# Identity products on TensorE in two waits ahead of the MLP of a diffusion layer

**Profiler page.** One profiled execution on the slowest core, in us unless ns is written; L12 is line 12 of the kernel. 1 busy time (PEld: TensorE's weight loads), 2 busy tenths in 40 slices (PEclk: granted clock), 3 DMA queues, 4 the chain that ended last, 5 costly groups with the idle time before them and its releaser, 6 DMA issues.

```text
span 387.9 us, 4895 instructions; the slowest of 8 cores (380.0 to 387.9 us)
## 1 busy us (share of the span) xinstructions
PE 349.4 (90%) x1972; PEld 278.6 (72%) x1972; DVE 270.9 (70%) x292; ACT 217.8 (56%) x275; POOL 19.4 (5%) x38
## 2 busy tenths in 40 slices
PE   1978988889999999999988999978949999999993
PEld 1966857778888786777756777756738888888882
DVE  3783648579995937827660754579968699987485
ACT  3882437881836143808420821569366998976552
POOL 2000001000110112111111000000000000000000
PEclk9999999989999999999998999989969999999997
DMA  7999999951849499599968626986996999999701
GB/s 212 296 339 346 335 339 338 334 191 45 273 143 272 140 276 314 196 279 312 278 142 269 204 79 232 324 313 232 342 332 216 303 330 350 340 342 344 282 3 54
DMA packets 18631, 99.75 MB, mean 257 GB/s; under 512 B 2208, under 2 KB 2352, under 8 KB 10160
## 3 DMA queue, kind: packets, MB, share of 16 engines
q1 hardware_dynamic: 13536, 82.28, 64.1%
q0 software_dynamic: 4640, 16.79, 14.0%
q10 hardware_dynamic: 432, 0.37, 0.3%
HBM read 98.90 MB, written 0.52 MB: 256 GB/s over the span
## 4 chain that ended last, share of the span: by engine, by line
PE 66%; DMA 16%; DVE 10%; ACT 3%; issue 2%; SPq 2%; DVEq 0%; ACTq 0%
PE ps L1182 20%; PE ps L1184 19%; PE ps L1183 19%; DMA ada_w<-in_ada 7%; DMA mod_w<-in_mod_w 6%; DMA w_raw<-in_w_stream 4%; DVE w_lo L332 3%; PE ps L1349 2%; PE ps L1197 2%; PE ps L1334 2%; SPq L380 1%; ACT w_hi L469 1%; ACT h_raw L492 1%; SPq L383 1%; DVE xh L1107 1%
## 5 line engine op out<-in xcount | busy, mean ns | idle before, releaser
L332 DVE TENSOR_TENSOR w_lo<-w_raw,w_hi 128x2048 fp32r<-128x2048 f32 (+1 forms) x60 | 131.2, 2215 | 18.1 <-ACT w_hi L469 17.7
L469 ACT ACTIVATE w_hi<-w_raw 128x2048 fp32r<-128x2048 f32 x56 | 104.8, 1906 | 22.1 <-DMA w_raw<-in_w_stream 22.0
L1182 PE MATMUL ps<-w_hi,h_hi 128*128 128x512 f32 x208 | 83.9, 404 | 2.1 <-DVE h_lo L743 2.1
L1184 PE MATMUL ps<-w_hi,h_lo 128*128 128x512 f32 x208 | 81.7, 393 | 0.0
L1183 PE MATMUL ps<-w_lo,h_hi 128*128 128x512 f32 x208 | 81.6, 392 | 0.0
L492 ACT ACTIVATE xt<-xt,sh,a 128x128 f32<-128x128 f32 x64 | 25.6, 482 | 62.6 <-DVE xt L762 62.6
L1182 PEld LDWEIGHTS ps<-w_hi,h_hi 128*128 128x128 f32 x208 | 39.6, 190 | 13.5 <-issue 3.2
L1184 PEld LDWEIGHTS ps<-w_hi,h_lo 128*128 128x128 f32 x208 | 39.4, 190 | 8.7
L1183 PEld LDWEIGHTS ps<-w_lo,h_hi 128*128 128x128 f32 x208 | 39.7, 191 | 7.8
L1182 PE MATMUL ps<-w_hi,own_hi 128*128 128x512 f32 x64 | 27.0, 422 | 2.6 <-DVE w_lo L332 2.6
L1182 PE MATMUL ps<-tab_hi,x_hi 128*128 128x256 f32 x64 | 19.4, 304 | 9.1 <-DVE tab_lo L751 9.1
(11 more groups left out here) (214 smaller groups left out, 522.8 us busy)
## 6 DMA issues: line engine op xcount, KB each, us to landing
w_raw<-in_w_stream SPq DMA_DIRECT2D x58, 1024.0 KB, 9.6
ada_w<-in_ada SPq DMA_DIRECT2D x8, 1024.0 KB, 23.8
gate_w<-in_gate_w POOLq DMA_DIRECT2D x16, 512.0 KB, 8.9
mod_w<-in_mod_w POOLq DMA_DIRECT2D x16, 512.0 KB, 7.0
x_all<-in_x SPq DMA_DIRECT2D x8, 512.0 KB, 10.2
xt<-in_xt SPq DMA_DIRECT2D x8, 512.0 KB, 7.8
dft_raw<-in_dft SPq DMA_DIRECT2D x4, 256.0 KB, 10.0
ctx_rows<-in_ctx SPq DMA_DIRECT2D x2, 512.0 KB, 9.3
```

What stands on the lines that cost most here:

```text
L332: engine.tensor_tensor(w_lo[s][:, rows, :], w_raw[s][:, rows, :], w_hi[s][:, rows, :].bitcast(F32), ALU.subtract).then_inc(done, 1)
L469: A(w_hi[s][:], w_raw[s][:], ACT.Copy).then_inc(whi, 1)
L1182: M(dst, lhsT=l_hi, rhs=r_hi, start=first, stop=False, skip_group_check=shared)
L1184: return M(dst, lhsT=l_lo, rhs=r_hi, start=False, stop=last, skip_group_check=shared)
```

**Old kernel.**

| quantity | before |
| --- | --- |
| time, median of 2 runs | 409.01 us (391.39 to 426.63) |
| the profiled execution's own time | 389.74 us |
| its span, slowest core (core 2) | 387.9 us |
| spans of the 8 cores | 380.0 to 387.9 us |
| PE busy | 349.4 us (90%) |
| DVE busy | 270.9 us (70%) |
| ACT busy | 217.8 us (56%) |
| DMA | 99.75 MB, mean 257 GB/s |
| chain that ended last | PE 66%, DMA 16%, DVE 10%, ACT 3% |

**Computes.**

```python
x = x + g1 * y_x                                   # y_x = y @ w_out
h2 = _modulate(_rms_norm(x, norm2_gain[l]), sh2, sc2)
x = x + g2 * _sq_relu_mlp(h2, w_mlp1[l], w_mlp2[l])  # square(relu(h2 @ w1)) @ w2
...
return _rms_norm(x, final_gain)
```

**Patch.** A helper `fill(count)` issues `count` float32 products of the 128x128 identity with itself into bank 6 of PSUM. Twelve of them stand behind the second gate's products, ahead of the wait on `gate_done`, and ten behind the eight transposes of xh, ahead of `up(0)`. No instruction reads the result; the next writer of bank 6 is `turn_hidden(0)`.

```diff
             transposes(RT_BANK, ret, range(4)).then_inc(rT_mm, 1)
 
+            def fill(count):
+
+                for _ in range(count):
+                    M(ps[:, 6, 0:P], lhsT=ident, rhs=ident, start=True, stop=True)
+
             def gate(q, half):
...
             gate(1, 0)
             gate(1, 1)
+            fill(12)
             pe.wait_ge(gate_done, 2)
             for half in range(2):
                 pe.wait_ge(x2hat_done, half + 1)
                 transposes(X2T_BANK[half], xh, range(4 * half, 4 * half + 4)).then_inc(x2T_mm, 1)
+
+            fill(10)
 
             def up(j):
```

**Predicted.** The prediction took a chain over VectorE, ScalarE and TensorE, with two TensorE waits and half clock behind them, as the bound; 1.5 plus 0.4 us saved, 1.9 us in all, gave 388.6 us, range 385.5 to 394.0.

**After the run.** Faster: a run takes 0.69% less time than it did.

The ratio of the time after to the time before is 0.9931, with a 95% interval of 0.9907 to 0.9955: faster by 0.7%, about 2.7 us of 391 us, and well inside 2%.

A forecast was written before the change was run, and what follows sets the result against it.

The forecast's parts named there:

- within 2%: Whole kernel: the time changes by no more than 2% either way; chance 0.92.
- the products fit into the waits: TensorE's two waits, for xh and h_lo: twelve products in 2.8 us and ten in 2.35 us should just fit.
- the first MLP products would run at full pace: Seven products from 288.50 to 291.63 us: 1.6 us in place of 3.13 us if the clock holds, 1.5 us saved.
- the first transposes would save 0.4 us: First four transposes of xh, behind the first wait: 0.44 us in place of twice that, 0.4 us saved.
- the weights would follow: DMA share 0.64 just behind the place, 0.01 at the end, so the weights should keep up; no time given.
- The way to a slower time: Both waits: at a fallen clock twelve take 5.6 us, ten 4.7; first MLP product some 4 us later, kernel about 394 us.

**Why the prediction was right, and one of its terms too small.**

The prediction was 388.6 us, from a gain of 1.9 us, within a range of 385.5 to 394.0 and with "within 2%" as the likeliest outcome. The time fell by 0.7%, about 2.7 us, and its median of 391.19 us lies in the range. The direction and the mechanism held; one term was mis-sized. That the figure lies so near owes something to luck: the sum started from 388.6 + 1.9 = 390.5 us, below the 391 us from which the ratio counts, and the gain was 0.8 us too small; the two errors partly cancel.

The main cause of the gain is TensorE's granted clock. Before, it was at 0.50 to 0.53 of full speed (the 1.2 GHz level) on most cores from the end of the first wait of 3.4 us, and on all of them for the first 3 to 6 us of the MLP; after, it is 1.00 (2.4 GHz) through the same stretch on all eight. The stage from the second gate's products to the last matmul fell from 102.34 to 99.72 us in the mean of the cores. With the 22 products left in place but cut to 32 columns of weights and 2 moving columns, the stage took 102.5 and 102.8 us and the clock fell as before: it is the array at work in the waits that pays, and not the number of instructions. Whether the amount of work counts, or the short idle time that it leaves (0.77 and 0.32 us, against 2.62 and 0.98 us with the small products), was not told apart. The page "TensorE: Matmul & The Clock Gate" of the Trainium skill (Part 1, What's actually happening) says that "the default state is throttled, and activity releases the throttle"; the trace agrees, with products 0.43 us apart behind the waits and 0.23 us apart once they have run for some microseconds.

Point by point:

- That the products fit into the waits and cost nothing on the path: right in the outcome. They were put at 2.8 and 2.35 us and took 2.84 and 2.40 us. The transposes start 5.32 us behind the gate's products both before and after, and 0.77 and 0.32 us of idle time are left. One reading behind this was off: the second wait was read as 286.4 to 288.50, about 2.1 us, into which 2.35 us do not fit. They fit because the transposes take 1.06 us at full clock in place of 1.79, and so the wait is longer: with the twelve products alone it measured 2.55 us.
- That the first MLP products would run at full pace, 1.5 us saved: right for the core it was read from, too small for the kernel. This is the step that was mis-sized. The prediction counted seven products at half pace, read on core 2 alone, the slowest core of the profile, and that core had the shortest stretch at half clock: 3.13 us, against 4.85 to 5.71 us on the other seven. From the first MLP product to the last matmul, core 2 took 92.23 us and the mean of the cores was 93.08; all take 90.79 after. So the term measured 2.29 us in the mean, and 1.44 us on core 2. The metric is the slowest core of each execution, and which core that is changes (core 2 before, core 5 after); so the mean was the better figure to take, and the 2.7 us measured bear it out.
- That the first transposes would save 0.4 us: nearly right. The transposes to the first MLP product fell from 3.94 to 3.61 us in the mean, 0.33 us (0.31 on core 2). Five cores gained 0.47 us and two nothing, because those two had come out of the same wait at full clock before. Together with 2.29 this is the 2.62 us of the stage.
- That the weights would follow: right. TensorE waits 0.8 and 0.3 us in all from the gate's products to the end, and for no DMA.
- The way to a slower time, that the clock falls in spite of the products, which then hold the first MLP product up: it did not happen with both groups, but the mechanism is real. With the ten products alone behind an open first wait, they took 4.30 to 4.41 us on three of twelve cores, mostly at the lower clock, and the first MLP product came 2.2 us late. The twelve are what keeps the ten cheap.

Neither wait alone was the cause. With the twelve alone, all transposes ran at full clock, but six of eight cores fell to half clock in the MLP after a second wait of 2.55 us; the stage fell by 1.11 us. With the ten alone it fell by 1.57 us.

**What to carry to other kernels.**

Where a wait of a few microseconds stands ahead of a long run of matmuls, look at the granted clock behind it and count the products that run at half pace, on every core: that count, times what one loses (here 0.43 - 0.23 = 0.20 us), is about the most that keeping the clock up can give. Products that nobody reads cost nothing on the path here, as they ended inside the waits at full clock; let them end with some tenths of a microsecond to spare, fill all neighbouring waits of the chain together, and check that the instruction behind them starts when it did. On several cores take the mean over the cores, not the slowest core of one trace.

**What the runs showed of the hardware.**

With the first wait filled and a second one of 2.55 us open, the clock fell on six of eight cores. Ahead of that wait stood 0.78 us of idle time and 1.07 us of transposes; what these did to the clock is not told apart. The clock can also fall late. With the twelve products alone, core 0 came out of that wait at full clock and fell in the midst of uninterrupted products, some 1.5 us on. Its timeline:

```profile
286.87 0.50 PE L1182 MATMUL ps<-w_hi,h_hi 128*128 128x512 f32 x1 [2.56 <-DVE h_lo L743]
287.21 0.40 PE L1183 MATMUL ps<-w_lo,h_hi 128*128 128x512 f32 x1
...
288.13 0.46 PE L1184 MATMUL ps<-w_hi,h_lo 128*128 128x512 f32 x1
288.40 0.63 PE L1182 MATMUL ps<-w_hi,h_hi 128*128 128x512 f32 x1
...
291.38 0.56 PE L1183 MATMUL ps<-w_lo,h_hi 128*128 128x512 f32 x1
291.78 0.39 PE L1184 MATMUL ps<-w_hi,h_lo 128*128 128x512 f32 x1
```

The starts are 0.23 us apart up to 288.13, 0.43 from 288.40 to 291.38, and 0.23 again from 291.78: a slow product need not stand right behind a wait.

Cores with the same program and the same waits came out differently: before the change, two of eight were at full clock after the open first wait of 3.4 us, and the steps at half clock in the MLP numbered 6 to 12. The Trainium skill, "TensorE: Matmul & The Clock Gate", Part 1, says that the count of slow products is "run-variable" and tells of one kernel with "6, 11, or 14" of them behind its start; these traces, with 6 to 12 behind a wait, agree that it varies. A count from one core of one execution is therefore a sample, and not the price.
